# Forgetting heads with their bias rows in the low-key matmul, and an output projection that begins with its forgetting half

## The chip, the cores and the metric

The kernel runs on one core of one Trainium2 chip. The metric is the device time of one execution in microseconds (us); of several runs the median is given. All times below are of that core.

## The reference

One decoder block for 1024 positions of width 1024, in float32. Sixteen heads of 64 work on the same input: eight sparse heads (DSA, each query sees the 256 best keys by an index score) and eight forgetting heads (FoX, each logit gets a bias from a running sum of log forget gates). Each half of the heads' output is RMS-normed on its own, both are joined and projected by `w_out`; then come a gated residual, a modulated norm and a SwiGLU feed-forward. Cut to what matters here:

```python
def fox_attention(q, k, v, log_f):
    cum = jnp.cumsum(log_f, axis=1)
    ...
        logits = jnp.einsum('bqhd,bshd->bhqs', qb, k) * scale
        bias = cq.transpose(0, 2, 1)[..., :, None] - cum_keys[..., None, :]
        logits = jnp.where(causal[None, None], logits + bias, -jnp.inf)
        p = jax.nn.softmax(logits, axis=-1)
        return jnp.einsum('bhqs,bshd->bqhd', p, v)

def hybrid_mixer(h, ...):
    ...
    y = jnp.concatenate([rms_norm(o_d, dsa_norm_g), rms_norm(o_f, fox_norm_g)], axis=-1)
    return y @ w_out
```

## The kernel before

Positions lie in 8 tiles of 128 (`TT`), the width in 8 tiles of 128 (`KT`); a PSUM bank holds 128 x 512 (`BANK`). A value that goes through TensorE is split into a rounded high part and a low part (value minus high part), and a product is made as high x high, high x low and low x high (`three`). Each engine has its own hand-written order of work, and semaphores join them.

**Attention.** The heads run one after the other: 0 to 7 are the forgetting ones, 8 to 15 the sparse ones. Each head has 8 units, one for each query tile t, with keys 0 to 128(t+1), so one bank for t below 4 and two from there on, 12 banks a head. TensorE's order (line 2183) is, at step s: logits of unit s, transposes of the probabilities of unit s-2, values of unit s-3. VectorE adds the mask and finds the row minimum of each unit (`biased`, line 1656, one custom operation), ScalarE makes the exponentials (`expo`) and evacuates the transposes. The logits of unit u wait until VectorE has done unit u-2.

For each head POOL prepares (`prepare`, line 842): `QT`, the query rounded, in both halves of the partitions; `KA`, the key rounded, in both halves; `KB`, the low part of the key. VectorE then puts the low part of the query into the lower half of `QT` (`query_lo`). So `QT` x `KA` gives (high + low query) x high key, and `QT` x `KB` adds the low key. For a forgetting head there is a third matmul ahead of these in each bank (line 2162): `CQ` x `CK`, of which only 4 of 128 rows are not zero; they hold ones and the running sums of the gates (high and low part), loaded for each head by `load_cum` on the SP queue. POOL fills both tiles whole before that (lines 834 to 837).

VectorE has more to do beside this: the rest of the top-k choice in heads 0 to 2 (`advance`), in heads 4 to 11 four modulation steps a head (`modulation`, line 1686, each 128 x 1024 from a weight tile that SP loads), in head 12 squares of the forgetting half, in head 14 its scaling. POOL rotates the sparse heads' rows in heads 3 to 5 (`rotate`). Two units each in heads 1 and 2 have transposes of the angles too (`("C", i)`), which ScalarE evacuates.

**The passage to the output projection.** After the last values VectorE normalises head 15, squares the last 128 columns of the sparse half, ScalarE takes the root (`roots(0)`), VectorE scales the eight tiles of the sparse half (`scaled(t, 0)`). The result `O` is then turned: 16 groups (`Y_GROUPS`: k = 4 to 7, the forgetting half, for both halves of the positions, then k = 0 to 3, the sparse half) of four transposes each into banks 4 to 7. ScalarE evacuates a group twice, into `yh` (rounded) and `hf2` (unrounded), and VectorE makes `yl = hf2 - yh`. A group waits until the group four ahead of it has left its bank (`yt_act`). Then the projection runs: for each tile t and each half of the columns (result q = 2t + nh, bank q % 4) 8 x 3 matmuls over k; from the second tile on the residual tile before it is turned (`turn2`) for the feed-forward.

Of the kernel before, what the change touches and what calls it, by code (L numbers as in the profile page):

```python
# [18 lines left out]
F32 = mybir.dt.float32  # L19
F32R = mybir.dt.float32r  # L20
I32 = mybir.dt.int32
# [103 lines left out]

Y_GROUPS = [(k, half) for ks in (range(KT // 2, KT), range(KT // 2)) for half in range(2) for k in ks]
# [98 lines left out]
def build(nc, x, c, positions, ada_w, ada_b, norm_attn_g, w_in, b_forget, dsa_norm_g, fox_norm_g,  # L225
# [14 lines left out]
    with ExitStack() as ctx:  # L240
# [100 lines left out]
        hf2 = at(128, "hf2", [P, 2, BANK])  # L341
# [103 lines left out]
        strip_ok = sem("strip_ok")  # L445
        md_ms = sem("md_ms")
# [16 lines left out]
        yt_act = sem("yt_act")  # L463
# [72 lines left out]
        def _(sp):  # L536
# [68 lines left out]
            def load_cum(hd):  # L605
                if hd >= 2:
                    sp.wait_ge(qk_pe, TT * (hd - 1))
                sp.dma_start(CK[0:2, hd % 2, :].bitcast(F32), cum_dram[:, hd, :]).then_inc(ckb_in[hd % 2], 16)
                sp.dma_start(CQ[2:4, hd % 2, :].bitcast(F32), cum_dram[:, hd, :]).then_inc(ckb_in[hd % 2], 16)


            for ch in range(1, NC):
# [7 lines left out]
                if ch == 6:  # L620
                    sp.wait_ge(strip_ok, 6)
# [167 lines left out]
        def _(pool):  # L789
# [44 lines left out]
            for dst, value in ((CQ, 1.0), (CK, -1.0)):  # L834
                pool.memset(dst[:].bitcast(I32), 0).then_inc(strip_ok, 1)
                pool.wait_ge(strip_ok, 1 if value > 0 else 3)
                pool.memset(dst[0:4].bitcast(F32), value).then_inc(strip_ok, 1)
# [4 lines left out]
            def prepare(hd):  # L842
# [6 lines left out]
                pool.tensor_copy(KA[i][:], Kd[b][:]).then_inc(qk_hi, 1)  # L849
                pool.wait_ge(qk_hi, 2 * hd + 2)  # L850
                pool.tensor_tensor(KB[i][:], Kd[b][:], KA[i][:].bitcast(F32), ALU.subtract).then_inc(k_lo, 1)
# [120 lines left out]
        def _(act):  # L972
# [172 lines left out]
            roots(0)  # L1145

            act.wait_ge(w_ready, N_PROJ + N_OUT)
            for g, (k, half) in enumerate(Y_GROUPS):
                cols = slice(half * BANK, (half + 1) * BANK)
                act.wait_ge(yt_pe, g + 1)  # L1150
                act.activation(yh[:, k, cols], PS[:, 4 + g % 4, :], ACT.Identity, scale=gains[:, 1, k:k + 1]).then_inc(yt_hi, 1)
                if g >= 2:
                    act.wait_ge(yt_lo, g - 1)
                act.activation(hf2[:, g % 2, :], PS[:, 4 + g % 4, :], ACT.Identity,
                               scale=gains[:, 1, k:k + 1]).then_inc(yt_act, 1)
# [175 lines left out]
        def _(dve):  # L1331
# [324 lines left out]
            def biased(u):  # L1656
# [6 lines left out]
                if hd < NH:  # L1663
                    dve.wait_ge(strip_ok, 6)
# [59 lines left out]
            for s in range(UNITS):  # L1724
# [19 lines left out]
                advance(CHOICE_LATE.get(s, 0))  # L1744
            normalise(2 * NH - 1)
            dve.wait_ge(on_done, 2 * NH)
# [10 lines left out]

            dve.wait_ge(yroot, 2)
            dve.reciprocal(rstd[:, 1, 0:TT], stat[:, 3, 0:TT]).then_inc(yrstd, 1)
            dve.wait_ge(yrstd, 2)  # L1760
            for t in range(TT):
                scaled(t, 0)
# [575 lines left out]
```

## Time and profile before

| | us |
|---|---|
| median of 3 runs | 1453.04 (1450.92 to 1457.05) |
| the profiled execution | 1455.72 |
| its span, first to last instruction | 1453.9 |
| TensorE busy | 1372.5 (94%) |
| VectorE busy | 998.1 (69%) |
| POOL busy | 806.3 (55%) |
| ScalarE busy | 700.6 (48%) |

The attention lies between 384 and 677 us, the passage between 677 and 697, the projection between 697 and 791; the feed-forward follows. In the profile PE is TensorE, DVE is VectorE, ACT is ScalarE, POOL is GpSimd and SP the queue that issues the loads. Matmuls overlap, so what one costs in a stream is read from the starts of two neighbours and not from its own duration. The granted clock is given as a share of full speed: 1.00 is 2.4 GHz, 0.50 is 1.2 GHz.

### The profile page before, as it was taken

What the parts mean: (1) busy time and instruction counts of PE and PEld (TensorE: products, weight loads), DVE (VectorE), ACT (ScalarE), POOL (GpSimd) and SP (SyncE); (2) the same over time, 40 slices, a digit from 0 to 9 for tenths busy, and PEclk for the clock granted to TensorE, in tenths of its full rate; (3) what the DMA queues carried; (4) which work ended last, traced back from release to release, by engine and by line L of the source; (5) the groups of instructions that cost most, each with busy time, mean ns of one, the idle gap of its engine ahead of it and who ended that gap; (6) DMA issues with size and microseconds to landing.
All of it is one profiled execution on the core that took longest, in us unless ns stands there. A gap on an engine that the chain in (4) does not pass through costs nothing.

```text
span 1453.9 us, 20421 instructions
## 1 busy us (share of the span) xinstructions
PE 1372.5 (94%) x7099; PEld 1169.0 (80%) x7099; DVE 998.1 (69%) x1600; ACT 700.6 (48%) x1384; POOL 806.3 (55%) x531
## 2 busy tenths in 40 slices
PE   1899889999999999998999799999999999999997
PEld 0788778888799999897888588888888888788776
DVE  5743879999476778976455856666556555578697
ACT  4523345562366667676434444333333333454535
POOL 2231303324225423570002999898988885699785
PEclk9999999999999999998899899999999999999999
DMA  9121212343333867511411133333333233998864
GB/s 380 49 80 51 87 47 92 102 147 110 110 77 99 263 181 215 158 64 30 159 44 49 39 109 109 109 109 109 110 109 107 73 110 128 355 400 279 291 222 156
DMA packets 126287, 200.60 MB, mean 138 GB/s; under 512 B 10637, under 2 KB 60997, under 8 KB 125162
## 3 DMA queue, kind: packets, MB, share of 16 engines
q1 hardware_dynamic: 126186, 199.30, 41.4%
q8 instruction: 57, 0.93, 0.3%
q14 instruction: 44, 0.36, 0.1%
HBM read 156.99 MB, written 42.27 MB: 137 GB/s over the span
## 4 chain that ended last, share of the span: by engine, by line
PE 76%; DVE 11%; POOL 5%; issue 3%; ACT 1%; SPq 1%; DMA 1%; ACTq 0%; DVEq 0%; POOLq 0%
PE PS L2002 18%; PE PS L2003 18%; PE PS L2004 18%; PE PS L2176 8%; PE PS L2145 4%; POOL rawb L946 3%; PE PS L2163 2%; PE PS L2164 2%; POOL BS L953 2%; DVE AS L1873 1%; PE PS L2162 1%; DVE acc L1377 1%; PE PS L2206 1%; DVE junk L1708 1%; DVE PS L1925 1%
## 5 line engine op out<-in xcount | busy, mean ns | idle before, releaser
L934 POOL TENSOR_TENSOR WS<-WSf,WS 128x512 fp32r<-128x512 f32 x110 | 171.3, 1564 | 0.7 <-ACT WS L1196 0.7
L1196 ACT CAST WS<-WSf 128x512 fp32r<-128x512 f32 x110 | 68.4, 622 | 207.6 <-POOL WSf L924 206.7
L924 POOL TENSOR_TENSOR WSf<-rawg 128x512 f32<-128x512 f32 x55 | 76.7, 1394 | 160.8 <-PE PS L2004 159.7
L2176 PE MATMUL PS<-Vn,PT 128*128 128x64 f32 x1152 | 142.6, 269 | 0.0
L2002 PE MATMUL PS<-yh,WS 128*128 128x512 f32 x352 | 137.2, 390 | 2.9 <-DVE yl L1793 2.9
L2176 PEld LDWEIGHTS PS<-Vn,PT 128*128 128x128 f32 x1152 | 138.8, 192 | 0.6
L2004 PE MATMUL PS<-yh,WS 128*128 128x512 f32 x352 | 137.0, 389 | 0.0
L2003 PE MATMUL PS<-yl,WS 128*128 128x512 f32 x352 | 136.9, 389 | 0.0
L2002 PE MATMUL PS<-BS,AS 128*128 128x512 f32 x308 | 121.0, 393 | 5.8 <-DVE x1s L1957 3.0
L2003 PE MATMUL PS<-BS,AS 128*128 128x512 f32 x308 | 120.6, 391 | 0.0
L2004 PE MATMUL PS<-BS,AS 128*128 128x512 f32 x308 | 120.5, 391 | 0.0
L1873 DVE TENSOR_TENSOR AS<-rawa,AS 128x512 fp32r<-128x512 f32 x77 | 86.7, 1135 | 43.2 <-ACT AS L1255 42.9
L1123 ACT ACTIVATE LP<-LP,nmin 128x128 f32<-128x128 f32 (+7 forms) x128 | 99.8, 780 | 31.3 <-DVE nmin L1673 29.4
L1118 ACT COPY PT<-PS 128x512 f32<-128x512 f32 (+1 forms) x192 | 85.1, 477 | 58.7 <-PE PS L2145 57.7
L2002 PE MATMUL PS<-XH,WS 128*128 128x512 f32 x264 | 104.6, 396 | 7.3 <-DVE XL L1826 7.3
L848 POOL CAST QT<-Qd 128x1024 fp32r<-128x1024 f32 x16 | 18.0, 1122 | 166.1 <-PE PS L2164 106.8
L953 POOL TENSOR_TENSOR BS<-rawb,BS 128x512 fp32r<-128x512 f32 x57 | 88.2, 1552 | 37.3 <-ACT BS L1259 37.2
L2003 PE MATMUL PS<-XL,WS 128*128 128x512 f32 x264 | 104.4, 395 | 0.0
L2004 PE MATMUL PS<-XH,WS 128*128 128x512 f32 x264 | 104.2, 395 | 0.0
L1514 DVE TENSOR_SCALAR_CACHE_REDUCE marks_c<-sel,bis 128x640 f32<-128x640 f32 (+4 forms) x134 | 102.0, 815 | 0.5
L946 POOL TENSOR_TENSOR rawb<-rawb 128x512 f32<-128x512 f32 x55 | 86.5, 1584 | 7.8 <-DMA rawb<-in_w_down_dram 7.7
L1056 ACT ACTIVATE PS<-sel,bis 128x896 f32<-128x896 f32 x64 | 67.6, 1056 | 47.8 <-DVE bis L1569 37.1
(323 smaller groups left out, 3781.6 us busy)
## 6 DMA issues: line engine op xcount, KB each, us to landing
rawb<-in_w_down_dram SPq DMA_DIRECT2D x132, 256.0 KB, 4.9
rawa<-gu_scratch SPq DMA_DIRECT2D x77, 256.0 KB, 5.0
gu_scratch<-GS SPq DMA_DIRECT2D x55, 256.0 KB, 4.7
raw<-in_w_in_dram SPq DMA_DIRECT2D x24, 512.0 KB, 3.9
rawg<-in_w_gate_dram SPq DMA_DIRECT2D x22, 512.0 KB, 4.6
rawu<-in_w_up_dram SPq DMA_DIRECT2D x22, 512.0 KB, 4.3
adar<-in_ada_w_dram SPq DMA_DIRECT2D x18, 512.0 KB, 6.0
ada<-in_ada_w_dram SPq DMA_DIRECT2D x8, 1024.0 KB, 9.9
```

Of the source, the lines that this page charges most:

```text
L924: pool.tensor_tensor(WSf[m % N_SLOT][:], left(i, mat, a), left(i, mat, b), ALU.add if sign > 0 else ALU.subtract).then_inc(ws_sum, 1)
L934: pool.tensor_tensor(lo, WSf[m % N_SLOT][:] if b else left(i, mat, a), hi.bitcast(F32), ALU.subtract).then_inc(ws_ready, 1)
L946: pool.tensor_tensor(r[:, 0, :], r[:, 0, :], r[:, 1, :], ALU.add if RIGHT[DOWN[m // PAIRS]][2] > 0 else ALU.subtract).then_inc(gb_sum, 1)
L953: pool.tensor_tensor(b[:, 1, :], rawb[m % DOWN_RAW_B][:, 0, :], b[:, 0, :].bitcast(F32), ALU.subtract).then_inc(gb_lo, 1)
L1118: act.copy(PT[:, u % 2, b * BANK:b * BANK + w], src[:, 0:w]).then_inc(tp_ev, 1)
L1123: act.activation(LP[:, u % 3, 0:n], LP[:, u % 3, 0:n], ACT.Exp, bias=nmin[:, u:u + 1], scale=-1.0, accum_out=sums[:, u:u + 1]).then_inc(ex ...
L1514: did(dve.tensor_scalar(marks[0][:, n_tk % 2, 0:P * (t + 1)], view(t), limit, 0.0, op, ALU.add, accum_out=col(0, t)))
L1873: dve.tensor_tensor(AS[m % DOWN_SLOTS][:, 1, :], rawa[m % DOWN_RAW_A][:], AS[m % DOWN_SLOTS][:, 0, :].bitcast(F32), ALU.subtract).then_inc ...
L2002: pe.matmul(dst, left[0], right[0], start=first, stop=False)
L2003: pe.matmul(dst, left[0], right[1], start=False, stop=False)
L2004: return pe.matmul(dst, left[1], right[0], start=False, stop=last)
L2176: last = pe.matmul(PS[:, 6 + hd % 2, t * DH:(t + 1) * DH], PT[:, u % 2, j * P:(j + 1) * P], Vn[(hd // 4) % 2][:, j, cols], start=j == 0, s ...
```

## The change

It has two parts.

In a forgetting head the bias matmul and the low-key matmul become one. `CQ` and `CK` now hold in rows 0 to 63 the rounded query and the low part of the key (POOL writes them in `prepare`: one more cast, and the subtraction goes to `CK` instead of `KB`), and in rows 64 to 67 the ones and the running sums. `QT` x `KA` comes first, the merged matmul over 68 rows second. The low query times the low key is no longer formed in these heads. The first fill of both tiles covers only the four rows, after the last weight split. TensorE waits at a forgetting head's first logits for the new cast as well.

In the passage `hf2` and its evacuation are gone: VectorE makes the low part straight from the bank (`y_low`). Four of these come ahead of the squares, two ahead of the sparse reciprocal, two between the first four and the last four scalings, eight behind them. A group waits for the low part of the group four ahead. `roots(0)` on ScalarE moves behind the eight forgetting groups. TensorE makes the forgetting half of the results q = 0 and 1 behind the eighth group and of q = 2 and 3 behind the twelfth, into banks 0 to 3; the main loop adds only the sparse half to these four results.

```diff
-            for dst, value in ((CQ, 1.0), (CK, -1.0)):
-                pool.memset(dst[:].bitcast(I32), 0).then_inc(strip_ok, 1)
-                pool.wait_ge(strip_ok, 1 if value > 0 else 3)
-                pool.memset(dst[0:4].bitcast(F32), value).then_inc(strip_ok, 1)
+            pool.wait_ge(w_ready, N_PROJ)
+            pool.memset(CQ[DH:DH + 4].bitcast(F32), 1.0).then_inc(strip_ok, 1)
+            pool.wait_ge(strip_ok, 1)
+            pool.memset(CK[DH:DH + 4].bitcast(F32), -1.0).then_inc(strip_ok, 1)
+            pool.wait_ge(strip_ok, 2)
...
                 pool.tensor_copy(KA[i][:], Kd[b][:]).then_inc(qk_hi, 1)
+                if hd < NH:
+                    pool.tensor_copy(CQ[0:DH, b, :], Qd[b][0:DH, :]).then_inc(cq_ready, 1)
                 pool.wait_ge(qk_hi, 2 * hd + 2)
-                pool.tensor_tensor(KB[i][:], Kd[b][:], KA[i][:].bitcast(F32), ALU.subtract).then_inc(k_lo, 1)
+                low, rows = (CK[0:DH, b, :], slice(0, DH)) if hd < NH else (KB[i][:], slice(0, P))
+                pool.tensor_tensor(low, Kd[b][rows, :], KA[i][rows, :].bitcast(F32), ALU.subtract).then_inc(k_lo, 1)
...
-            roots(0)
-
             act.wait_ge(w_ready, N_PROJ + N_OUT)
             for g, (k, half) in enumerate(Y_GROUPS):
+                if g == KT:
+                    roots(0)
                 act.wait_ge(yt_pe, g + 1)
                 act.activation(yh[:, k, cols], PS[:, 4 + g % 4, :], ACT.Identity, scale=gains[:, 1, k:k + 1]).then_inc(yt_hi, 1)
-                if g >= 2:
-                    act.wait_ge(yt_lo, g - 1)
-                act.activation(hf2[:, g % 2, :], PS[:, 4 + g % 4, :], ACT.Identity,
-                               scale=gains[:, 1, k:k + 1]).then_inc(yt_act, 1)
...
+            def y_low(g):
+                k, half = Y_GROUPS[g]
+                cols = slice(half * BANK, (half + 1) * BANK)
+                dve.wait_ge(yt_hi, g + 1)
+                dve.scalar_tensor_tensor(out=yl[:, k, cols], in0=PS[:, 4 + g % 4, :], scalar=gains[:, 1, k:k + 1],
+                                         in1=yh[:, k, cols].bitcast(F32), op0=ALU.mult, op1=ALU.subtract).then_inc(yt_lo, 1)
+
             normalise(2 * NH - 1)
+            for g in range(KT // 2):
+                y_low(g)
             dve.wait_ge(on_done, 2 * NH)
...
+            for g in range(KT // 2, KT // 2 + 2):
+                y_low(g)
             dve.wait_ge(yroot, 2)
             dve.reciprocal(rstd[:, 1, 0:TT], stat[:, 3, 0:TT]).then_inc(yrstd, 1)
             dve.wait_ge(yrstd, 2)
-            for t in range(TT):
+            for t in range(TT // 2):
                 scaled(t, 0)
-            for g, (k, half) in enumerate(Y_GROUPS):
-                dve.wait_ge(yt_act, g + 1)
-                dve.wait_ge(yt_hi, g + 1)
-                dve.tensor_tensor(yl[:, k, cols], hf2[:, g % 2, :], yh[:, k, cols].bitcast(F32), ALU.subtract).then_inc(yt_lo, 1)
+            for g in range(KT // 2 + 2, KT):
+                y_low(g)
+            for t in range(TT // 2, TT):
+                scaled(t, 0)
+            for g in range(KT, 2 * KT):
+                y_low(g)
...
+                        pe.wait_ge(cq_ready, SEM_USED + hd + 1)
...
+                    pe.matmul(dst, q, KA[i][:, b:b + w], start=True, stop=False)
                     if hd < NH:
-                        pe.matmul(dst, CQ[:, hd % 2, t * P:(t + 1) * P], CK[:, hd % 2, b:b + w], start=True, stop=False)
-                    pe.matmul(dst, q, KA[i][:, b:b + w], start=hd >= NH, stop=False)
-                    last = pe.matmul(dst, q, KB[i][:, b:b + w], start=False, stop=True)
+                        last = pe.matmul(dst, CQ[0:DH + 4, hd % 2, t * P:(t + 1) * P], CK[0:DH + 4, hd % 2, b:b + w],
+                                         start=False, stop=True)
+                    else:
+                        last = pe.matmul(dst, q, KB[i][:, b:b + w], start=False, stop=True)
...
+            dsa_rows, fox_rows = range(KT // 2), range(KT // 2, KT)
             for g, (k, half) in enumerate(Y_GROUPS):
+                if g == KT:
+                    pe.wait_ge(yt_lo, KT // 2)
+                    for q in range(2):
+                        out_part(q, fox_rows, True, False)
+                if g == KT + KT // 2:
+                    for q in range(2, 4):
+                        out_part(q, fox_rows, True, False)
                 pe.wait_ge(yn_ok, TT if k >= KT // 2 else TT + 4 * (half + 1))
                 if g >= 4:
-                    pe.wait_ge(yt_act, g - 3)
+                    pe.wait_ge(yt_lo, g - 3)
...
+                    if q < 4:
+                        done = out_part(q, dsa_rows, False, True)
+                    else:
                         pe.wait_ge(x1_ok, q - 3)
+                        done = out_part(q, range(KT), True, True)
```

`out_part(q, ks, first, last)` is the inner loop of the projection for one result: for each k of `ks` the three matmuls of `three`, with the first starting the bank and the last closing it where `first` and `last` say so.

## Rows read from the trace of the kernel before

**Rows 1.** Page, part 4: the chain that ended last, shares by engine.
```profile
PE 76%; DVE 11%; POOL 5%; issue 3%; ACT 1%; SPq 1%; DMA 1%; ACTq 0%; DVEq 0%; POOLq 0%
```

**Rows 2.** Busy times by head 1, 3, 4, 5, 7, 8: length, PE, PEld, DVE, ACT, POOL, clock, DMA.
```profile
398.03:417.88 19.85, 19.61 (x153) 18.43 (x153) 15.68 (x28) 11.74 (x29) 8.34 (x7) 1.00 0.58 138
...
437.97:456.51 18.54, 18.54 (x146) 17.59 (x146) 8.06 (x19) 11.99 (x29) 9.02 (x6) 1.00 0.22 71
456.51:475.38 18.87, 18.73 (x146) 17.66 (x146) 15.22 (x23) 12.00 (x29) 8.81 (x5) 1.00 0.48 128
475.38:493.91 18.53, 18.53 (x145) 17.58 (x145) 15.26 (x24) 11.47 (x29) 13.03 (x7) 1.00 0.88 250
...
512.44:530.97 18.53, 18.53 (x146) 17.57 (x146) 13.56 (x24) 11.99 (x29) 5.79 (x5) 1.00 0.58 173
530.97:547.32 16.35, 16.35 (x134) 15.66 (x134) 13.59 (x24) 11.62 (x28) 5.23 (x4) 1.00 0.65 185
```

**Rows 3.** Timeline of PE in head 4: start, duration, instruction, count.
```profile
472.67 0.40 PE L2162 MATMUL PS<-CK,CQ 128*128 128x512 f32 x1
472.90 0.39 PE L2163 MATMUL PS<-KA,QT 128*128 128x512 f32 x1
```

**Rows 4.** Timeline of POOL in heads 3 and 4.
```profile
436.58 1.04 POOL L848 CAST QT<-Qd 128x1024 fp32r<-128x1024 f32 x1 [15.63 <-PE PS L2164]
...
438.68 2.36 POOL L851 TENSOR_TENSOR KB<-Kd,KA 128x1024 fp32r<-128x1024 f32 x1
...
459.54 5.68 POOL L863 TENSOR_TENSOR RX<-RX,turnF 128x1024 f32<-128x1024 f32 x2
```

**Rows 5.** Timeline of DVE in head 2; in brackets the idle time before, and its releaser.
```profile
436.62 1.23 DVE L1673 CUSTOM_DVE_ANT_0 LP<-PS,strip 128x1024 f32<-128x1024 f32 x1 [1.39 <-PE PS L2164]
```

**Rows 6.** Timeline of PE in head 2.
```profile
433.83 0.33 PE L2145 MATMUL PS<-ident,LP 128*128 128x128 f32 x1 [0.48 <-ACT turnF L1105]
```

**Rows 7.** The modulation line: shortest, median, longest of one in ns; first, last start.
```profile
L1686 DVE SCALAR_TENSOR_TENSOR g1b<-adar,cact,g1b x6: 1280/2724/2930, 460.1 to 482.0; 128x1024 f32<-128x1024 f32 x6
```

**Rows 8.** Timeline of PE in the passage.
```profile
676.65 1.04 PE L2206 MATMUL PS<-ident,O 128*128 128x128 f32 x8
...
682.28 2.25 PE L2206 MATMUL PS<-ident,O 128*128 128x128 f32 x8 [3.29 <-DVE O L1719]
685.98 11.50 PE L2206 MATMUL PS<-ident,O 128*128 128x128 f32 x40 [1.45 <-ACT hf L1154]
697.13 0.78 PE L2002 MATMUL PS<-wo,yh 128*128 128x512 f32 x1
```

**Rows 9.** Groups of DVE instructions in the passage: count, busy us, mean ns, idle before.
```profile
L1767 DVE TENSOR_TENSOR yl<-hf,yh 128x512 fp32r<-128x512 f32 x16 | 11.0, 691 | 6.2 <-ACT hf L1154 6.2
L1719 DVE TENSOR_SCALAR O<-O,rstd 128x512 f32<-128x512 f32 x8 | 3.3, 482 | 0.0
L1708 DVE CUSTOM_DVE_ANT_0 junk<-O 128x128 f32<-128x128 f32 x8 | 2.3, 291 | 0.3
L1700 DVE TENSOR_TENSOR O<-PS,rinv 128x512 f32<-128x512 f32 x1 | 0.7, 692 | 0.0
```

**Rows 10.** Timeline of ACT in the passage.
```profile
686.30 0.69 ACT L1154 ACTIVATE hf<-PS,vecT 128x512 f32<-128x512 f32 x1
686.87 0.70 ACT L1151 ACTIVATE yh<-PS,vecT 128x512 fp32r<-128x512 f32 x1
```

**Rows 11.** The chain in order of time: start, us, whose work.
```profile
697.48 0.43 PE PS L2002
...
719.70 0.87 PE PS L2220 x8
...
731.48 0.87 PE PS L2220 x8
```

**Rows 12.** Busy times of two stretches, columns as in rows 2.
```profile
682.00:683.00 1.00, 0.72 (x4) 0.71 (x4) 1.00 (x4) 1.00 (x3) 0.00 (x0) 0.50 0.00 0
...
156.00:158.00 2.00, 2.00 (x6) 1.52 (x6) 1.75 (x3) 0.80 (x1) 0.60 (x1) 0.50 0.28 106
```

**Rows 13.** Timeline of PE among the index scores.
```profile
153.78 0.50 PE L2085 MATMUL PS<-kai,qti 128*128 128x512 f32 x1 [1.45 <-DVE sel L1478]
```

## What the change was expected to do

> **What bounds the kernel now.** I read the chain of work that ended last first: three quarters of the span lie on TensorE, a tenth on VectorE [rows 1]. The change touches two stages, so I read those stages and not the averages.
>
> The first is the attention over the eight forgetting heads (heads 0 to 7, up to 531 us). Cut at the first logits matmul of each head, the table of busy times shows TensorE busy for the whole of each head at full granted clock: 18.54 us for head 3, 18.53 for head 7 [rows 2]. Head 8 is the first sparse head. It has the same tiles, transposes and values matmuls, but no bias matmul, and takes 16.35 us [rows 2]. The same table has VectorE's load, which decides what comes late next: 8.06 us in head 3, 13.56 in head 7, 13.59 in head 8, but 15.22 and 15.26 in heads 4 and 5 and 15.68 in head 1 [rows 2].
>
> The second is the passage from attention to the output projection. The values end near 676.7; TensorE turns four groups, stands 3.29 us for the scaled sparse half, turns two more, and then ten in 11.5 us [rows 8]. That is 1.15 us a group, set not by TensorE but by ScalarE, which evacuates each group twice [rows 10] at 0.57 us start to start, 2 x 0.57 = 1.14. The projection's first matmul starts about 697.1, 20.4 us after the first transposes. From there TensorE is the only bound: a tile of 48 matmuls and 8 transposes takes 731.48 - 719.70 = 11.78 us, of which the transposes take 0.87, so 10.91 / 48 = 0.227 us a matmul [rows 11].
>
> **Part 1, the bias rows in the low-key matmul.** Each bank of logits of a forgetting head loses one matmul, 12 a head and 96 in all. A removed 512-column matmul is worth 0.23 us, its start to the next one's [rows 3]; narrower ones are worth less. The best price of the dozen is the comparison already in the trace: 18.53 - 16.35 = 2.18 us a head, 17.4 us for eight [rows 2]. The merged matmul contracts over 68 rows instead of 128. No row has such a form, so I bound it: as fast as the 128-row matmul that it replaces, or slower by as much as the whole saving. A gain is excluded, since the streamed columns stay the same. I take the first end, because the pitch of 0.23 us in rows 3 is that of a stream of 512 columns and does not change with what is in them.
>
> Added work: POOL casts the query half once more for each forgetting head. The cast of 128 x 1024 takes 1.04 us and the subtraction 2.36 [rows 4]; the new cast has half the partitions and the same length, so 1.04, and between 0 and 1.04 at the bounds. Behind it on POOL wait the low keys, for which TensorE waits at the head's start. POOL begins a head's preparation when the head before last has issued its logits, one head (16 us) ahead of need, and three operations end 4.46 us later [rows 4]; 5.5 us still fits three times over. So the cast is free on TensorE's path; without that cover it would cost 8.3 us. It also comes ahead of POOL's rotation, which starts 1.04 us later in heads 4 and 5. POOL's fills at the start get shorter, and the wait on the last weight split waits for POOL's own earlier work; both are hidden under the projection, at no cost.
>
> Now what is late next. If TensorE's head shrinks to 16.35 us, heads 6 and 7 have the VectorE load of head 8, which runs at 16.35 with TensorE fully busy; head 3 has less. These three give 2.18 each, 6.5 us. Head 0 I count with 2.0. Heads 1 and 2 carry what is left of the top-k choice on VectorE, and TensorE already stands in them: 0.48 us in head 2 for ScalarE's evacuation of an angle [rows 6], behind exponentials that wait for VectorE. VectorE works almost without a gap from 424 us and only then idles 1.39 us [rows 5]; seven of the head's twelve removed matmuls lie in that stretch (about 1.2 us) and turn into a longer stand. Heads 1 and 2 therefore keep about 1.1 us each, between 0 and 2.18. In heads 4 and 5 VectorE's modulation steps are stretched from 1.28 to a median of 2.72 us [rows 7] while POOL rotates for 5.68 us [rows 4], so VectorE fills 15.2 of the new 16.35 us, 93%, against 83% in head 8. I take half again, 1.1 us each, between 0 and 2.18. Sum of part 1: 6.5 + 2.0 + 4 x 1.1 = 12.9 us; ends 8.5 and 17.4.
>
> Here a rule of the Trainium skill speaks against the change. What the rows show is that same step of 1.28 us alone and up to 2.93 beside POOL's work [rows 7]. The page "SBUF — State Buffer", section "Who interferes with whom", says that a VectorE instruction with two SBUF inputs and a GpSimd instruction that reads SBUF exclude each other, and that the later one waits in full. By it the added cast is not only POOL's: it can hold VectorE. What that would make of the time is the second rival below.
>
> **Part 2, the passage.** Removed: the second ScalarE evacuation of each group, 16 of 0.57 us [rows 10]. VectorE instead forms the low part straight from the bank, one operation of 128 x 512 with one PSUM input. Its nearest row is the subtraction that it replaces, 0.69 us [rows 9]; I take that, since both are two-input passes over 512 columns, with 0.6 and 0.8 as ends. Moved: four low parts ahead of the squares, two ahead of the sparse root, two between the two halves of the scaling, and 48 of the projection's 384 matmuls (the forgetting half of four of its 16 results) in between the transposes.
>
> VectorE after the values: normalising 0.7, four low parts 2.8, squares 2.3, two low parts 1.4, four scalings 1.6, two low parts 1.4, four scalings 1.6, eight low parts 5.5: 17.3 us [rows 9], about 18 with the short operations between. TensorE: 64 transposes at 0.13 us (8.3) and 48 matmuls at 0.227 (10.9): 19.2 us. So VectorE no longer sits alone on the path; TensorE has work at each of its waits. Step by step from 676.65: groups 0 to 3 until 679.0, groups 4 to 7 at VectorE's 0.69 until 681.5, first two results until 687.0 (the first four scalings are done at about 687), groups 8 to 11 until 689.2, next two results until 694.7, last groups until 696.8. The main projection then starts at 696.8 instead of 697.1 and has 48 matmuls less: 0.3 + 10.9. At the old start the clock was at half, and the first two matmuls took 0.43 instead of 0.23 [rows 11]; a TensorE that is not idle before gains that back, 0.4 us, together 11.6 to 12. I take 12.0. What follows (the root of each tile, its turn, the feed-forward's first load, which waits for the last turn) hangs on the projection's tiles and moves with them. The sparse root moves behind eight ScalarE evacuations, done by about 682.5, before the squares end; no cost, and 0.6 us for each evacuation that is late.
>
> **Sum.** 12.9 + 12.0 = 24.9 us. The profiled execution took 1455.7 us around its span of 1453.9, so it would be 1430.8. It lies 2.7 us above the median of the runs, 1453.04; I carry the difference over to the median: 1453.0 - 24.9 = 1428.
>
> **Rivals.** (1) VectorE hides in all heads, and part 1 gives its full 17.4: 1453.0 - 17.4 - 12.0 = 1424. For it: even in heads 4 and 5 VectorE has over 1 us of room [rows 2]. Against it: TensorE stands in heads 1 and 2 now. (2) The added cast holds VectorE: 1.04 us in each of heads 4 to 7, which have modulation steps right behind POOL's preparation, 4.2 us more: 1432. That is the rule quoted above. Against it: head 8 has POOL's subtraction beside the same step, and TensorE does not stand. (3) The granted clock falls in the passage. It fell to 0.50 after TensorE's stand at 679 and stayed there while it only turned groups [rows 12]; now there are still eight groups, paced by VectorE, ahead of the first matmuls. Twenty-four matmuls at 0.43 instead of 0.23, plus slower turns, cost 5 to 7 us: 1434. (4) The 68-row matmul eats the saving, and part 1 does not do what it says: 1441. (5) Slower than before: TensorE's new stands in the forgetting heads take its clock to half there. At 155 us a stand of 1.45 us [rows 13] was followed by a granted 0.50 [rows 12]. At half clock a 512-column matmul goes from 0.23 to 0.43 [rows 11], so a head goes from 16.35 to about 30 us, 14 us more; from two such heads on (25 / 14 = 1.8) the kernel is slower than before, with three it takes 1470. Against it: the clock is 1.00 in all heads of rows 2, with the 0.24 us that TensorE stands in head 1, and I expect no stand above about 1.2 us.
>
> **How the numbers follow.** Forecast 1428: 0.48. Rival 1: 0.20. Rival 2: 0.12. Rival 3: 0.10. Rival 4: 0.05. Rival 5: 0.03. The remaining 0.02 is for an unnamed stall that leaves the time as it was. The forecast's own ends, 8.5 + 11 and 17.4 + 12.5, give 1433 and 1423. The range of 8 in 10 has to reach rivals 1 to 3 at least: 1422 to 1435. A measurement here tells 0.5%, 7 us, from no change; so faster is below 1446: 0.95. Within: 0.02. Slower: 0.03.
>
> **What would show it.** Heads 3, 6 and 7 at 16.35 us from first logits to first logits; heads 1, 2, 4 and 5 between 16.4 and 18.9, with TensorE waiting for ScalarE or VectorE in them. The merged matmul 0.23 us behind its neighbour. In the passage no stand of TensorE above 1 us, clock 1.00, and the last group's transposes some 20 us after the values; the projection's last tile about 25 us earlier than before. The prediction is wrong if the sparse heads change their 16.35 us, if heads 4 and 5 grow, or if the clock falls in either stage.

## The result and the profile after

The changed kernel takes 1441.33 us, median of 9 runs (1435.67 to 1447.47), against 1454.30 us of 9 runs of the kernel before beside it: a ratio of 0.9906, 95% interval 0.9889 to 0.9922. It is faster by 13 us where 25 were forecast, and lies outside the range. The profiled execution took 1443.54 us around a span of 1441.8.

Where the 12.1 us between the two spans came from is read off by laying landmarks of both traces side by side:

| stretch | before, us | after, us | difference |
|---|---|---|---|
| start to head 0's first logits | 383.69 | 382.93 | -0.76 |
| heads 0 to 7 | 147.28 | 146.25 | -1.03 |
| sparse heads, to the first transposes of the passage | 145.68 | 145.67 | -0.01 |
| passage, to the first turned tile | 43.05 | 30.42 | -12.63 |
| the rest | 734.20 | 736.53 | +2.33 |

The passage gave what was forecast. The forgetting heads gave 1 us instead of 12.9, and that is nearly the whole miss. So the first view to read is the busy times by head, as in [rows 2]. The columns are the head's stretch and length, PE, PEld, DVE, ACT and POOL busy with their counts, the granted clock, DMA share and GB/s. Heads 0 to 7 of the changed kernel:

```profile
382.93:395.20 12.27, 10.78 (x75) 9.48 (x76) 9.80 (x22) 10.67 (x25) 7.09 (x6) 1.00 0.77 216
395.20:414.10 18.90, 17.82 (x141) 16.51 (x141) 16.34 (x28) 11.49 (x29) 11.97 (x9) 1.00 0.57 139
414.10:433.33 19.23, 17.86 (x142) 16.54 (x142) 14.16 (x24) 12.64 (x31) 5.33 (x5) 1.00 0.22 50
433.33:449.74 16.41, 16.41 (x135) 15.70 (x134) 8.06 (x19) 11.66 (x29) 9.97 (x7) 1.00 0.31 93
449.74:472.80 23.06, 21.55 (x134) 20.13 (x134) 16.84 (x23) 12.05 (x29) 11.90 (x8) 0.78 0.42 115
472.80:492.75 19.95, 18.37 (x135) 17.21 (x134) 16.61 (x24) 10.81 (x29) 11.02 (x6) 0.91 0.76 222
492.75:511.18 18.43, 16.60 (x135) 15.80 (x134) 15.70 (x24) 12.85 (x30) 5.58 (x4) 1.00 0.89 276
511.18:529.18 18.00, 18.00 (x132) 17.32 (x133) 11.52 (x23) 10.63 (x26) 5.10 (x5) 0.91 0.55 150
```

Heads 0 to 3 are shorter by 2.07, 0.95, 0.86 and 2.13 us. Head 4 is *longer* than before by 4.19 us, head 5 by 1.42, and heads 6 and 7 gain 0.10 and 0.53. The clock column says that it was not full in heads 4, 5 and 7, where [rows 2] have 1.00.

What happened in head 4 shows when three engines are read around the same moment. First GpSimd, from the added cast (L852) on, with the two instructions of the rotation (L867) one by one; the columns are start, duration, engine and line, operation:

```profile
450.30 1.03 POOL L852 CAST CQ<-Qd 64x1024 fp32r<-64x1024 f32 x1
451.31 2.36 POOL L855 TENSOR_TENSOR CK<-Kd,KA 64x1024 fp32r<-64x1024 f32 x1
453.63 2.35 POOL L867 TENSOR_TENSOR RX<-RX,turnF 128x1024 f32<-128x1024 f32 x1
455.94 3.36 POOL L867 TENSOR_TENSOR RX<-RX,turnF 128x1024 f32<-128x1024 f32 x1
```

VectorE in the same timeline, its modulation steps (L1686) and the biased logits behind them (L1673):

```profile
453.05 4.02 DVE L1686 SCALAR_TENSOR_TENSOR g1b<-adar,cact,g1b 128x1024 f32<-128x1024 f32 x1
456.99 0.55 DVE L1673 CUSTOM_DVE_ANT_0 LP<-PS,strip 128x384 f32<-128x384 f32 x1
...
457.46 2.92 DVE L1686 SCALAR_TENSOR_TENSOR g1b<-adar,cact,g1b 128x1024 f32<-128x1024 f32 x1
460.31 0.68 DVE L1673 CUSTOM_DVE_ANT_0 LP<-PS,strip 128x512 f32<-128x512 f32 x1
```

And TensorE, whose idle time stands in brackets with its releaser:

```profile
458.22 0.40 PE L2176 MATMUL PS<-CK,CQ 68*128 68x512 f32 x1
458.46 0.23 PE L2174 MATMUL PS<-KA,QT 128*128 128x128 f32 x1
...
461.05 0.50 PE L2174 MATMUL PS<-KA,QT 128*128 128x512 f32 x1 [1.51 <-DVE nmin L1673]
```

The step of 1.28 us alone [rows 7] takes 4.02 us. It starts at 453.05, while GpSimd still works on the subtraction behind the cast (L855, until 453.67). The first rotation instruction starts right behind that one and goes ahead of the step that is already waiting; the step ends 1.1 us after it. The next step, 2.92 us, ends 1.1 us after the second rotation instruction. Before, the rotation had begun at 459.54 [rows 4], ahead of the first step at 460.1, so a step waited for the rest of one instruction alone, and 2.93 us was the longest [rows 7]. The logits at 460.31 are therefore late and TensorE stands 1.51 us for them. Then the clock goes; columns as in the first fence:

```profile
462.00:472.00 10.00, 10.00 (x42) 9.22 (x41) 6.46 (x11) 5.09 (x13) 1.53 (x2) 0.50 0.73 203
```

Ten microseconds at 0.50, the lower of the two levels. A head of 16.4 us, 1.5 us of standing and some 5 us of half-speed work make the 23.06. Head 5 has the same step (4.06 us) and stand (1.58 us). The first two rows of TensorE's fence also have the 68-row matmul: the next matmul starts 0.24 us after its 512 columns began, as in [rows 3].

Head 7 lost its gain in another way. The timeline of the changed kernel again, SyncE's issues in head 6, and TensorE at head 7's first logits:

```profile
495.34 2.95 SPq L676 DMA_DIRECT2D qk_scratch<-RX  x2
498.78 2.02 SPq L651 DMA_DIRECT2D adar<-in_ada_w_dram  x2
503.02 1.12 SPq L598 DMA_DIRECT2D Qd<-qk_scratch  x2
...
505.48 0.43 SPq L608 DMA_DIRECT2D CK<-cum_scratch  x1
505.95 0.27 SPq L609 DMA_DIRECT2D CQ<-cum_scratch  x1
...
511.18 0.30 PE L2174 MATMUL PS<-KA,QT 128*128 128x128 f32 x1 [1.83 <-issue]
```

Head 7's bias rows (L608, L609) are issued last, behind the write-out of the rotated keys, two weight loads and head 8's queries and keys. TensorE stands 1.83 us for something that the trace does not name, and the clock falls to 0.57 between 513 and 517 us. In the trace before the rows were issued when they are here, but the head began later, at 512.44 us [rows 2]:

```profile
506.10 0.43 SPq L608 DMA_DIRECT2D CK<-cum_scratch  x1
```

The passage, as the chain of waits tells it (start, duration, whose work), to set against [rows 8] and [rows 11]:

```profile
676.12 1.67 PE PS L2243 x12
...
685.27 1.87 PE PS L2243 x16
...
692.62 1.75 PE PS L2243 x16
694.37 0.23 PE PS L2014
...
705.27 0.87 PE PS L2257 x8
```

The transposes (L2243) have projection matmuls between them, the clock between 676 and 705 us is 1.00, TensorE's only stand is 0.23 us, and the first matmul of the main loop takes 0.23 us where it took 0.43 [rows 11].

### The profile page after: what moved, and what is told of

Same layout as the page of the kernel before. It is cut to its first block, busy times and chain, and to the rows that moved or that the text cites. A ratio compares the mean times of both kernels' runs of the same rounds, so it can differ in the third digit from the quotient of the medians.

```text
span 1441.8 us, 20205 instructions
## 1 busy us (share of the span) xinstructions
PE 1358.0 (94%) x7003; PEld 1156.6 (80%) x7003; DVE 1002.4 (70%) x1600; ACT 689.2 (48%) x1368; POOL 808.6 (56%) x537
## 4 chain that ended last, share of the span: by engine, by line
PE 73%; DVE 13%; POOL 5%; issue 5%; ACT 1%; DMA 1%; SPq 1%; ACTq 0%; DVEq 0%; POOLq 0%
PE PS L2014 18%; PE PS L2015 18%; PE PS L2016 18%; PE PS L2191 7%; PE PS L2157 4%; POOL rawb L950 3%; PE PS L2174 2%; POOL BS L957 2%; DVE AS L1885 1%; PE PS L2179 1%; PE PS L2176 1%; DVE acc L1377 1%; DVE marks_c L1514 1%; DVE PS L1937 1%; DVE LP L1673 1%
## 5 line engine op out<-in xcount | busy, mean ns | idle before, releaser
L2191 PEld LDWEIGHTS PS<-Vn,PT 128*128 128x128 f32 x1152 | 141.8, 195 | 0.6
L849 POOL CAST QT<-Qd 128x1024 fp32r<-128x1024 f32 x16 | 17.6, 1099 | 161.3 <-PE PS L2176 59.6
L2157 PE MATMUL PS<-ident,LP 128*128 128x128 f32 x576 | 88.6, 282 | 2.5 <-ACT turnF L1109 1.8
```

Source lines behind the costliest of these rows:

```text
L2157: last = pe.transpose(dst[:, i * P:(i + 1) * P], src, ident[:])
L2191: last = pe.matmul(PS[:, 6 + hd % 2, t * DH:(t + 1) * DH], PT[:, u % 2, j * P:(j + 1) * P], Vn[(hd // 4) % 2][:, j, cols], start=j == 0, s ...
```

## The experiments

**Theory.** Two waits took the heads' gain. (a) The added cast pushes GpSimd's rotation back by its 1.03 us; the rotation holds VectorE's modulation step by that much longer; TensorE, whose head is shorter, stands for the logits behind it, and its clock falls. (b) Head 7's bias rows come late from SyncE's queue. **Rivals:** the heads' being shorter is enough without the cast; the merged pass or the cast costs something in itself; the passage gave less than it seems.

**The two halves alone.** The first run has the diff's passage and the old heads, the second the new heads and the old passage.

> The kernel before with the second part of the change alone (the new passage to the output projection); the forgetting heads as before. Theory: the passage did what the prediction says, so the first pair of turned tiles behind the output projection (719.70 us in the trace before) comes 12 to 13 us earlier, the granted clock stays 1.00 between the last normalise and that pair, and the kernel takes about 1442 us (before 1454.3 less 12.5). Rival: the passage earned less than it seems in the changed kernel, where head 8 already began 1.8 us earlier; then the pair comes only 8 to 10 us earlier and the time is 1445 us or more. Up to 2.5 us may be given back in the down projection, as in the changed kernel, whichever theory holds.

> The kernel before with the first part alone (bias rows in the low-key pass); the passage as before. Theory: the gain of some 6 us in heads 0 to 3 is lost again in heads 4 to 7, as in the trace of the changed kernel (heads 4 and 5 at 23.1 and 20.0 us instead of 18.9 and 18.5), so head 8 begins 1 to 3 us earlier than before and the kernel takes 1451 to 1454 us. Rival: heads 4 to 7 lose only beside the new passage or by chance of that one execution; then heads 4 and 5 take 17.5 us or less and the time is 1441 to 1444 us.

The passage alone takes 1438.42 us (4 runs, ratio 0.9895, 0.9876 to 0.9913), 3.6 under its forecast and no more than both halves together, whose interval it overlaps. Its trace has 30.4 us from the first transposes to the first turned tile, as in the changed kernel; the rival falls. (The pair comes 15.4 us earlier than before, but 2.7 of these lie ahead of head 0, which this run leaves alone.) The heads alone take 1457.56 us (1450.08 to 1467.63), ratio 1.0026, 0.9999 to 1.0053: they are no gain, and rather a loss, which the forecast of 1451 to 1454 did not have. Six of the 12 executions took 1450 to 1454 us and six 1461 to 1468, so the median lies in a gap; the trace is of one of the first six. In it heads 0 to 3 take 12.27, 18.78, 19.23 and 16.40 us, as in the changed kernel, and heads 4 and 5 23.00 and 23.32. So the loss has nothing to do with the new passage. Head 5 lost more here than in the trace of the changed kernel, which I had not expected.

**The rotation held.** In the changed kernel GpSimd waits ahead of each part of the rotation that falls into a head with modulation steps, until two of that head's four are done:

```diff
                 elif part == 1:
                     pool.wait_ge(rope_d, 2)
+                    pool.wait_ge(md_done, 2)
...
                 else:
                     pool.wait_ge(rope_d, 4)
+                    pool.wait_ge(md_done, 6)
```

> The changed kernel, with GpSimd's rotation in heads 4 and 5 waiting until VectorE has done that head's first two modulation steps (two constant waits). Theory (the rotation, pushed by the added cast, holds VectorE's modulation step, TensorE stands 1.5 us for it and its clock goes to half): the steps at t = 1 and 2 fall from 4.0 and 2.9 us to 1.3 to 1.5, the stand of 1.51 and 1.58 us behind them goes, the clock of heads 4 and 5 is 1.00, they take 16.4 to 17.3 us each (23.06 and 19.95 in the changed kernel), and the time is 1431 to 1434 us against 1441.3. Rival A (the modulation steps themselves, or the shorter heads, are what stands in the way): heads 4 and 5 stay over 19 us, 1440 to 1442 us. Rival B (the rotation, started later, holds the steps at t = 6 and 7 instead): the stand moves to the end of the head, 18 to 19 us each, 1437 to 1440 us.

1437.19 us, ratio 0.9891 (0.9864 to 0.9917). Heads 4 to 7 of its trace, columns as above:

```profile
449.05:465.51 16.46, 16.46 (x134) 15.77 (x134) 12.01 (x21) 11.37 (x28) 8.65 (x5) 1.00 0.49 129
465.51:481.88 16.37, 16.37 (x134) 15.69 (x133) 15.31 (x23) 10.33 (x26) 12.32 (x7) 1.00 0.91 264
481.88:501.88 20.00, 16.87 (x134) 15.85 (x134) 16.50 (x27) 14.04 (x34) 7.60 (x4) 1.00 0.91 284
501.88:521.50 19.62, 19.61 (x132) 18.95 (x133) 11.52 (x23) 10.69 (x26) 5.76 (x5) 0.83 0.50 138
```

The step at t = 1 takes 1.70 us, the next 1.28, and heads 4 and 5 run at 16.4 us with TensorE busy throughout and the clock at 1.00. That is (a), shown by the trace; rivals A and B fall. By its interval the time cannot be told from that of the changed kernel, and it misses its forecast by 3 us. The two lower rows say why: head 7 now comes up sooner, its first logits stand 2.61 us instead of 1.83, and its clock falls for longer. Of the 10.2 us that heads 4 and 5 gave, (b) took 3.2 back in heads 6 and 7.

**Head 7's rows first.**

```diff
                 if hd + 2 == NH:
+                    load_cum(hd + 1)
                     sp.wait_ge(rope_d, 6)
...
-                if 1 <= hd and hd + 1 < NH:
+                if 1 <= hd and hd + 2 < NH:
                     load_cum(hd + 1)
```

> The changed kernel, with the load of head 7's bias rows issued ahead of the rotated keys' write-out on SyncE instead of behind it, two weight loads and the load of head 8's queries and keys. Theory: head 7's first logits stand 1.83 us for these rows (the trace names no releaser), and TensorE's clock falls behind it; so the stand goes, heads 6 and 7 take 16.4 to 16.7 us each (18.43 and 18.00 in the changed kernel), and the time is 1437.5 to 1439 us against 1441.3. Rival: head 7 waits for something else, the cast or the low keys on GpSimd; then the stand stays within 0.3 us of 1.83 and the time within 1 us of 1441.3.

1439.87 us, ratio 0.9898 (0.9877 to 0.9920); by the times alone this cannot be told from the changed kernel. The trace tells more, here heads 6 and 7, columns as above:

```profile
491.06:510.56 19.50, 19.50 (x135) 18.83 (x134) 11.70 (x24) 10.73 (x26) 3.38 (x2) 0.83 0.72 206
510.56:526.96 16.40, 16.40 (x135) 15.69 (x134) 14.56 (x26) 11.65 (x28) 6.56 (x5) 1.00 0.67 193
```

Head 7's stand is gone and the head takes 16.40 us. This trace alone does not show that the load was its releaser: heads 4 to 6 took long here, so head 7 began 132.6 us after head 0, as in the trace of the heads alone, which has no stand there either although its load was not moved. Head 6 did not come down to 16.6: it begins at half clock, since head 5 (23.39 us, clock 0.78) fell for longer here than in the changed kernel's trace.

**Both edits.**

> The changed kernel with both edits together: the rotation held behind the first two modulation steps of heads 4 and 5, and head 7's bias rows loaded ahead of the write-out. Theory: the two causes are separate and are the whole of what the forgetting heads lost, so heads 3 to 7 all take 16.4 to 16.6 us at clock 1.00, head 0 to head 8 takes 132 to 133 us (146.3 in the changed kernel, 147.3 before), and the time is 1427 to 1431 us (1437.2 with the first edit alone, less the 6.8 us that its heads 6 and 7 take over 16.4). Rival: one edit only moves the stand to another load or step; then one of heads 4 to 7 still takes over 18 us and the time is 1434 us or more.

1426.77 us (1424.64 to 1432.80), ratio 0.9825, 0.9803 to 0.9848: 27.5 us under the kernel before, and the fastest version of this study. Heads 4 to 7 of its trace, columns as above:

```profile
449.86:466.26 16.40, 16.40 (x134) 15.72 (x134) 11.94 (x21) 11.34 (x28) 8.70 (x6) 1.00 0.50 130
466.26:482.67 16.41, 16.41 (x135) 15.70 (x134) 14.68 (x23) 10.79 (x27) 13.12 (x8) 1.00 0.93 280
482.67:500.40 17.73, 16.78 (x135) 15.76 (x134) 16.75 (x27) 12.59 (x32) 6.16 (x3) 1.00 0.88 270
500.40:517.47 17.07, 16.75 (x134) 15.77 (x134) 14.72 (x24) 11.53 (x28) 6.77 (x5) 1.00 0.70 195
```

The clock is 1.00 in all of them. Head 7 comes up as early as with the rotation held alone (117.8 us after head 0, there 116.9), and where it stood 2.61 us for its first logits there, it does not stand here. Only the load is different, so that is (b), shown. Heads 6 and 7 are still 1.3 and 0.7 us above the forecast of 16.4 (TensorE stands 0.29 and 0.66 us in head 6 for ScalarE's copies), so heads 0 to 7 take 134.8 us, not 132 to 133. The trace is of an execution of 1432.68 us; three of the five took 1424.6 to 1426.8, and what the heads took in those is not shown.

**The cast left out, and the cast alone.** These two ask which half of the edit does the harm. In the first, the changed kernel casts for heads 0 and 1 only (`if hd < 2:` for `if hd < NH:`). In the second, the kernel before keeps its three matmuls and gets the cast:

```diff
                 pool.tensor_copy(KA[i][:], Kd[b][:]).then_inc(qk_hi, 1)
+                if hd < NH:
+                    pool.tensor_copy(CQ[0:DH, b, :], Qd[b][0:DH, :]).then_inc(vec_ok, 1)
...
                         pe.wait_ge(ckb_in[hd % 2], 32 * (hd // 2 + 1))
+                        pe.wait_ge(vec_ok, SEM_USED + hd + 1)
```

> The changed kernel without the added GpSimd cast from head 2 on: the low-key pass of heads 2 to 7 multiplies with the high queries of heads 0 and 1 that still stand there. Everything else, the shortened heads too, is as in the changed kernel. Theory (the cast pushes the rotation by 1.03 us, and that makes the stand long): the step at t = 1 falls from 4.0 to about 3.0 us, the stand behind it from 1.5 to 0.5 us, the clock of heads 4 and 5 stays 1.00 and they take 16.6 to 17.2 us each; heads 6 and 7 stay over 18 us for want of head 7's bias rows, so 1436 to 1439 us. Rival (the heads that became shorter are enough, the cast matters not): the stand stays over 1.2 us, heads 4 and 5 take 19 us or more, 1440 to 1442 us.

> The kernel before with the added GpSimd cast alone: the bias rows lie 64 rows further down in their own matmul as before, the high queries are cast into the rows above them, where they meet zeros, and the three matmuls a block stay. The heads are as long as before. Theory (the cast's push is enough): heads 4 and 5 get a stand of 1.0 to 1.4 us behind the modulation step at t = 1, their clock falls for part of the head, they take 20 to 23 us instead of 18.9 and 18.5, and the time is 1457 to 1463 us (before 1454.4). Rival (it needs the shortened heads too): TensorE's longer heads hide the push but for about 1 us, heads 4 and 5 take 18.5 to 19.9 us at clock 1.00, and the time is 1454 to 1456.5 us.

Without the cast: 1438.04 us (1428.01 to 1447.41), ratio 0.9895 (0.9857 to 0.9933). In its timeline, the step at t = 1, the stand behind it, and the stand at head 5's first logits:

```profile
452.90 3.21 DVE L1686 SCALAR_TENSOR_TENSOR g1b<-adar,cact,g1b 128x1024 f32<-128x1024 f32 x1
...
460.09 0.50 PE L2174 MATMUL PS<-KA,QT 128*128 128x512 f32 x1 [0.70 <-DVE nmin L1673]
...
468.47 0.30 PE L2174 MATMUL PS<-KA,QT 128*128 128x128 f32 x1 [1.22 <-issue]
```

Step and stand are as the theory has them, and the clock of heads 4 and 5 stays 1.00. Head 5 takes 16.44 us; head 4 takes 18.88, over the 17.2 expected, since the next head's first logits stand 1.22 us besides. Head 7 stood 2.7 us at its first logits and took 24.39 us at 0.65. The median is where it was expected, but the runs differ by 19 us, more than I can explain, and the times do not tell the theory from its rival; what speaks against the rival is the stand of 0.70 us in the trace.

The cast alone: 1462.49 us (1458.26 to 1465.49), ratio 1.0054, 1.0035 to 1.0074. Twenty-one microseconds above the changed kernel, 8 above the kernel before, from eight casts of 1.03 us that TensorE never needs in a hurry. Its timeline in head 4, VectorE, GpSimd and TensorE:

```profile
459.89 6.12 DVE L1692 SCALAR_TENSOR_TENSOR g1b<-adar,cact,g1b 128x1024 f32<-128x1024 f32 x1
...
460.25 4.67 POOL L868 TENSOR_TENSOR RX<-RX,turnF 128x1024 f32<-128x1024 f32 x2
...
466.54 0.50 PE L2169 MATMUL PS<-CK,CQ 128*128 128x512 f32 x1 [1.22 <-DVE nmin L1679]
...
479.63 0.30 PE L2169 MATMUL PS<-CK,CQ 128*128 128x128 f32 x1 [3.09 <-issue]
```

Here the step waited for the end of the subtraction and for both rotation instructions, 6.12 us. TensorE stood only 1.22 us for it, and its clock stayed full in head 4. But SyncE's next weight loads wait for these steps, and head 5's bias rows come behind the loads: the second row is head 5's first logits, 3.09 us late, and head 5 takes 21.80 us at a clock of 0.84. So the cast's push is enough by itself, but by way of SyncE's queue as well as TensorE's stand. That head 5 waited for its bias rows is inferred from the queue's order: the keys issued just ahead of them landed at 479.11 us. Only head 7's rows were tried alone.

**The cast with the rotation held, and the two edits without the change.** The first is the run of the cast alone with the two waits of the held rotation; the second the kernel before with both edits.

> The kernel before with the added GpSimd cast (as in the run of the cast alone, 1462.5 us) and the rotation of heads 4 and 5 held behind their first two modulation steps. Theory (the cast costs nothing by itself, all of its 8 us comes by way of the rotation): the step of 6.12 us at t = 1 falls to 1.3 to 1.7, the stand of 3.09 us ahead of head 5 goes, heads 4 to 7 take 18.5 us each, and the time is 1453 to 1455 us. Rival (the cast or the wait for it costs something by itself): heads over 18.9 us, 1456 us or more.

> The kernel before with the two edits that made the changed kernel 14.6 us faster: the rotation held, head 7's bias rows loaded first. Theory (they give back only what the change lost): only the 0.3 us that head 4 takes over 18.53 us can go, so the time is 1453 to 1455 us against 1454.4. Rival (the edits are a gain of their own, with or without the change): 1450 us or less.

1455.16 us, ratio 1.0007 (0.9993 to 1.0021), and 1454.62 us, ratio 1.0000 (0.9986 to 1.0013). Heads 4 to 7 take 18.53 or 18.54 us each in both traces; heads 4 and 5 of the first, columns as above:

```profile
459.50:478.03 18.53, 18.53 (x146) 17.58 (x146) 11.97 (x23) 11.98 (x29) 10.05 (x7) 1.00 0.49 125
478.03:496.56 18.53, 18.53 (x146) 17.57 (x146) 14.57 (x24) 12.03 (x29) 11.04 (x7) 1.00 0.85 258
```

So by the medians the cast costs nothing of its own that can be told from zero (-1 to 3 us), its 8 us came by way of the rotation, and the edits are worth nothing where the change is not (within 2 us). They do not add to it, they let it have what it earned.

Both traces are of the longest of the 12 executions (1460.00 and 1458.34 us), and what is long in them is head 1, with 24.52 and 23.08 us against 19.85 before [rows 2]. In the first a top-k step of VectorE (L1614) took 7.19 us instead of 1.35: it began beside one of the added casts, and the subtraction and three fills of GpSimd behind that went ahead of it. TensorE stood 1.99 us for it. So in a single execution the cast can cost by another way than the rotation. In the second, which has no such cast, TensorE stood 1.37 us at head 1's first logits and the clock of the head was 0.85.

**What was given back at the end.** The 2.33 us behind the passage lie in the down projection, near its end. The timeline of the changed kernel there, VectorE, GpSimd and TensorE:

```profile
1399.08 1.78 DVE L1968 TENSOR_TENSOR PS<-CD,g2r 128x512 f32<-128x512 f32 x1
...
1399.04 1.26 POOL L950 TENSOR_TENSOR rawb<-rawb 128x512 f32<-128x512 f32 x1 [0.91 <-DMA rawb<-in_w_down_dram]
...
1401.63 0.80 PE L2014 MATMUL PS<-BS,AS 128*128 128x512 f32 x1 [4.06 <-DVE x1s L1969]
```

The same place in the timeline of the kernel before:

```profile
1413.39 0.69 DVE L1956 TENSOR_TENSOR PS<-CD,g2r 128x512 f32<-128x512 f32 x1
...
1413.43 1.77 POOL L946 TENSOR_TENSOR rawb<-rawb 128x512 f32<-128x512 f32 x1 [0.97 <-DMA rawb<-in_w_down_dram]
...
1414.86 0.60 PE L2002 MATMUL PS<-BS,AS 128*128 128x512 f32 x1 [2.96 <-DVE x1s L1957]
```

In the changed kernel GpSimd began 0.04 us ahead of VectorE, and VectorE's 0.69 us became 1.78; before, VectorE began 0.04 us ahead, and GpSimd took 1.77 instead of 1.26. TensorE stands 4.06 us in the one and 2.96 in the other, which is 1.1 of the 2.33 us. The other 1.2 are the clock behind the stand: 0.50 over the next 5.1 us and 0.94 over the 5 behind, where it was 0.67 and 1.00 before. In both GpSimd's instruction had waited for a load, so which of the two comes probably hangs on when that lands.

The new passage is not the cause. From the first turned tile to the end the traces of the heads alone and of the cast alone, with the old passage, take 734.1 and 736.6 us; those of the cast left out and of both edits, with the new one, 734.4 and 737.4. What else makes this stretch differ is not shown.

## Why the prediction was right and wrong

- **Heads 0 to 3** were right: 2.0 + 1.1 + 1.1 + 2.18 = 6.4 us forecast, 6.0 measured. So was the price of the merged matmul, 0.23 us a 512-column one, which ends rival 4.
- **The passage** was right: 12.0 us forecast, 12.6 measured, with each engine's turn about where the step-by-step list had it (the main projection 20.2 us after the first transposes by forecast, 19.3 measured). The clock did not fall there, which ends rival 3.
- **Heads 4 and 5** are where the sum failed, 7.8 us of it: a gain of 1.1 each was forecast, a loss of 4.19 and 1.42 came. The step that failed is the one on GpSimd. The prediction saw that the rotation "starts 1.04 us later in heads 4 and 5" and priced that at nothing, because the cast is hidden from the *head's start*. What waits for the rotation is VectorE's step, and that is in mid-head. The room was then judged by VectorE's share of the head (15.2 of 16.35 us, 93%), which says nothing of where in the head the time is wanted: the step held 4.02 us is a wait of 1.51 us on TensorE at one place, whatever idle time VectorE has later. Heads 4 and 5 growing and the clock falling are two of the signs that the prediction itself named for being wrong.
- **Rival 2** named the mechanism: GpSimd's work holds VectorE's step (1.28 us alone, 4.02 and 6.12 beside the subtraction and the rotation, 1.70 with the rotation held). The Trainium skill's page "SBUF — State Buffer", section "Who interferes with whom", has it that of two such instructions the later one waits in full. The traces agree that one of the two waits, but not always the later: in head 4 the step had begun 0.58 us before the rotation instruction that went ahead of it. The rival took the *cast* for what holds VectorE, at 1.04 us a head in heads 4 to 7. It was the subtraction and the rotation behind it, in heads 4 and 5 alone, and the price was not the push but what the clock made of it.
- **Rival 5** named that, too: stands in the forgetting heads that take the clock to half. It was held against it that no stand above about 1.2 us was to be expected, which rested on the step above; there were stands of 1.51, 1.58 and 1.83. The trace before had such a stand already: 1.34 us at head 1's first logits, which counts in the row of head 0, with the clock at 1.00 behind it. The 0.24 us that the prediction read from head 1's own row is not all of it. The rival's price was too high: 14 us a head for a head wholly at half clock, where head 4 had 10 us of it, at a cost of about 5.
- **Heads 6 and 7** were to give 2.18 each, "the VectorE load of head 8", and gave 0.10 and 0.53, another 3.7 us. VectorE was the wrong place to look: the bias rows of head 7 were issued at 506 us for a head that began at 512.44, so a head that begins 6 us earlier has nothing to begin with. The prediction never read SyncE's queue for what the earlier head would ask of it, and has no rival for it.
- **The sum.** With both causes out of the way heads 0 to 7 take 134.84 us instead of 147.28, 12.4 less (12.9 forecast), and the kernel 1426.8 us (1428 forecast). In the traces, the span with both edits is 23.0 us under the one before, for 24.9 forecast. What the change removes was sized rightly as a whole; by terms it was partly luck, since heads 4 and 5 then gave 2.5 and 2.1 us instead of 1.1 each, heads 6 and 7 gave 0.8 and 1.5 instead of 2.18 each. The sum left out what stands in the way.

## What to carry to other kernels

Price an added instruction by everything that is queued behind it on its engine, and by what *that* holds, not only by whether its own result is in time: eight casts that nobody waited for cost 8 us through a rotation behind them. Where a stage gets shorter, list each load that its next step needs, when it was issued and when the step began before; a margin below the gain turns into a stand. And read a stand of TensorE together with the granted clock right behind it: 1.5 us of standing cost 6.7 in head 4, so a wait that looks like a tenth of a head can take the gain of three, though a stand of the same length elsewhere cost no more than itself (below).

## What the runs showed of the hardware

The modulation step was held not only for what was left of one GpSimd instruction: it took 4.02 us beside the end of a subtraction and one rotation instruction, and 6.12 where both rotation instructions went ahead of it, against 1.28 alone. The hold goes both ways: the two rotation instructions take 5.67 us beside the steps and 4.67 where the step waited for both. In the down projection a lead of 0.04 us went with which engine waited; a step of VectorE that was already waiting did not go ahead of GpSimd's next instruction in three cases above (4.02, 6.12 and 7.19 us). In head 5 of the kernel before it did: the step took 2.62 us beside the subtraction, and the rotation instruction behind that took 3.35 instead of 2.35. What decides the order is not shown.

A stand of TensorE was followed by half clock for very different times: after 1.51 us in head 4 about 10 us, after 1.58 us in head 5 a clock of 0.91 over the head in one trace and, after 1.68 us, 23.32 us for the head in the heads-only run. After 1.22 us in the run of the cast alone it stayed full. Nor does the length of the stand decide. Head 1 of the passage alone, behind a stand of 1.54 us, and of the two edits without the change, behind 1.37 us, columns as above:

```profile
395.54:415.40 19.86, 19.62 (x152) 18.44 (x153) 15.68 (x28) 11.72 (x29) 8.34 (x7) 1.00 0.55 136
394.45:417.53 23.08, 22.84 (x152) 21.67 (x153) 15.69 (x28) 11.93 (x29) 8.33 (x7) 0.85 0.48 115
```

This probably has a part in the scatter of the times: the heads alone spread over 17.6 us from run to run, the passage alone over 3.3 us (4 runs). It is not all of it, since the stretch ahead of head 0, which has none of the changed heads, took 378.0 to 383.8 us over the eleven traces.
